# Matmuls with unread results between the units of the attention pipeline

### Which function is being tuned?

```python
def dsa_select_attend(q, qi, wi, k, v, ki, q_pos, k_pos, topk, rel_bias):
    causal = k_pos[None, :] <= q_pos[:, None]
    idx = jnp.einsum('thd,sd->ths', qi.astype(F32), ki.astype(F32))
    score = jnp.einsum('th,ths->ts', wi.astype(F32), jax.nn.relu(idx))
    score = jnp.where(causal, score, -jnp.inf)
    _, sel = lax.top_k(score, topk)
    ...
    logits = jnp.einsum('tgrd,tkgd->tgrk', qg, ks) * (ATT_HEAD_DIM ** -0.5)
    ...
    p = jax.nn.softmax(logits, axis=-1)
    o = jnp.einsum('tgrk,tkgd->tgrd', p, vs)
```

### Which lines change?

A function `warm(n)` issues n matmuls, each with the 128x128 identity as weights and 448 columns of keys as moving data, into columns 64 to 511 of bank 5, which nothing reads. It is called with 2 ahead of each score unit, 3 ahead of each value unit and 4 ahead of each `index_score`. When a group's denominators are complete and no new group is open, it either does nothing (within two slots of the completion) or first waits for VectorE's `on`; in value units it always goes on. While a group is open the fillers have neither start nor stop set.

```diff
+    den_open = []
+    den_done = []
+    slot_no = [0]
+
+    def warm(n):
+        if den_done and not den_open:
+            b, g, at = den_done[-1]
+            if slot_no[0] < at + 2:
+                return
+            pe.wait_ge(*E.on(b, g))
+        for i in range(n):
+            pe.matmul(k.ps[5][:, 64:512], lhsT=k.identb[:], rhs=k.kT[:, 0, 0:448], start=not den_open, stop=not den_open)
+
     def score(u):
         b, sc, hp = u
+        warm(2)
         x_free(("s",) + u)
...
         if jp == 0 and BGPOS[b, g]:
             pe.wait_ge(*E.on(*BG[BGPOS[b, g] - 1]))
+        if den_done and not den_open:
+            den_done[-1] = den_done[-1][0:2] + (-2,)
+        warm(3)
         pe.wait_ge(*E.l_ev(*u))
+        den_open.append((b, g))
...
         last.then_inc(*E.pv.up(b, g, jp))
+        if jp == (b + 2) // 2 - 1:
+            den_open.clear()
+            den_done.append((b, g, slot_no[0]))
...
     def index_score(b):
+        warm(4)
         x_free(("i2", b))
...
-        gs = gslot(n, it)
+        gs = slot_no[0] = gslot(n, it)
```

### Where does the old version spend its time?

One profiled execution on the slowest core, in us unless ns is written; L12 is line 12 of the kernel. 1 busy time (PEld: TensorE's weight loads), 2 busy tenths in 40 slices (PEclk: granted clock), 3 DMA queues, 4 the chain that ended last, 5 costly groups with the idle time before them and its releaser, 6 DMA issues.

```text
span 2972.7 us, 50269 instructions; the slowest of 8 cores (2929.9 to 2972.7 us)
## 1 busy us (share of the span) xinstructions
PE 2397.1 (81%) x16140; PEld 1221.0 (41%) x16140; DVE 1719.5 (58%) x3126; ACT 1213.0 (41%) x1840; POOL 640.1 (22%) x1088
## 2 busy tenths in 40 slices
PE   5884534667777789999998688887897885999999
PEld 3442322444455544444443233343443333444444
DVE  2556666787776543455457366565665663445546
ACT  2543359777787644211214233332432345221120
POOL 2652233322323320000002123222222224000000
PEclk9995555768898899999999799998999996999999
DMA  6212220333344372112200535336346325221102
GB/s 130 83 38 76 65 43 1 58 58 58 58 72 76 69 180 44 29 29 37 35 1 17 117 114 146 98 105 143 102 105 145 116 93 86 37 35 29 29 15 117
DMA packets 114907, 214.80 MB, mean 72 GB/s; under 512 B 8832, under 2 KB 47232, under 8 KB 114656
## 3 DMA queue, kind: packets, MB, share of 16 engines
q0 software_dynamic: 57536, 98.36, 19.5%
q1 hardware_dynamic: 57120, 113.23, 11.8%
HBM read 252.37 MB, written 49.17 MB: 101 GB/s over the span
## 4 chain that ended last, share of the span: by engine, by line
PE 60%; DVE 14%; issue 10%; ACT 7%; POOL 4%; DMA 4%; DVEq 1%; POOLq 0%; ACTq 0%; SPq 0%
PE psall L1376 16%; PE psall L1398 15%; PE psall L1680 5%; PE psall L1666 4%; PE psall L1769 3%; PE psall L1315 2%; ACT junk L946 2%; PE psall L743 2%; DVE QK L1918 2%; DVE t L1915 2%; DVE junk L1116 1%; PE psall L720 1%; DVE t L1916 1%; PE psall L1746 1%; PE psall L721 1%
## 5 line engine op out<-in xcount | busy, mean ns | idle before, releaser
L1398 PE MATMUL psall<-W,U 128*128 128x512 bf16 (+1 forms) x2176 | 476.2, 379 | 0.0
L1376 PE MATMUL psall<-HQ,W 128*128 128x512 bf16 (+1 forms) x2560 | 464.9, 344 | 11.2 <-DMA W<-w_mlp_in 11.2
L1424 ACT ACTIVATE R<-psall 128x512 bf16<-128x512 f32 (+1 forms) x320 | 160.3, 521 | 668.5 <-PE psall L1376 668.5
L1454 DVE TENSOR_TENSOR x<-x,psall 128x512 f32<-128x512 f32 (+1 forms) x544 | 371.8, 687 | 89.7 <-PE psall L1398 87.1
L1444 DVE TENSOR_TENSOR U<-R 128x512 bf16<-128x512 bf16 (+1 forms) x320 | 115.4, 377 | 367.5 <-ACT R L1424 367.5
L1376 PEld LDWEIGHTS psall<-HQ,W 128*128 128x128 bf16 x2560 | 217.5, 98 | 262.1 <-issue 23.6
L1398 PEld LDWEIGHTS psall<-W,U 128*128 128x128 bf16 (+1 forms) x2176 | 211.5, 99 | 252.3 <-issue 7.2
L1116 DVE TENSOR_SCALAR_CACHE_REDUCE junk<-acc,b_mid 128x640 bf16<-128x640 f32 (+6 forms) x168 | 236.8, 1409 | 21.3 <-POOL b_mid L991 7.9
L946 ACT ACTIVATE junk<-acc,b_mid 128x768 bf16<-128x768 f32 (+6 forms) x168 | 229.4, 1366 | 33.4 <-POOL b_mid L1001 23.9
L743 PE MATMUL psall<-Vall,pT 128*128 128x128 bf16 x1088 | 122.7, 230 | 74.5 <-ACT pT L912 55.9
L912 ACT ACTIVATE pT<-psall 128x1024 bf16<-128x1024 f32 (+1 forms) x144 | 140.0, 976 | 74.2 <-PE psall L723 37.6
(11 more groups left out here) (277 smaller groups left out, 4012.2 us busy)
## 6 DMA issues: line engine op xcount, KB each, us to landing
stb<-st_in SPq DMA_DIRECT2D x64, 512.0 KB, 4.7
r_s<-stb SPq DMA_DIRECT2D x64, 512.0 KB, 3.3
W<-w_mlp_in POOLq DMA_DIRECT2D x16, 1024.0 KB, 13.0
W<-w_mlp_out POOLq DMA_DIRECT2D x16, 1024.0 KB, 8.3
xs<-x_p SPq DMA_DIRECT2D x16, 512.0 KB, 4.2
x<-x_p SPq DMA_DIRECT2D x16, 512.0 KB, 8.8
RT<-rot SPq DMA_DIRECT2D x16, 512.0 KB, 5.2
y_p<-x SPq DMA_DIRECT2D x16, 512.0 KB, 2.6
```

The lines of the kernel that those rows point to most:

```text
L1376: last = pe.matmul(k.ps[u % 4][:, 0:n], lhsT=k.W1[fg % 3][:, kc, ffc * 128:(ffc + 1) * 128], rhs=k.HQ[:, kc, t0:t0 + n], start=(kc == 0), ...
L1398: last = pe.matmul(k.ps[4 + u % 4][0:n, :], lhsT=k.U[fg % 2][:, j, cols(c)], rhs=k.W2[fg % 3][:, j, half * 512:(half + 1) * 512], start=(j ...
L1424: act.activation(out=k.R[u % 2][:, 0:n], in_=k.ps[u % 4][:, 0:n], func=AF.Relu).then_inc(*E.u_r.up(l, fg, ffc, ti))
L1454: v.tensor_tensor(out=half_of(k, c, half), in0=half_of(k, c, half), in1=k.ps[4 + u % 4][0:rows(c), :], op=ALU.add).then_inc(*E.y_res.up(l, ...
```

### How fast was the old version?

| | |
|---|---|
| time, median of 3 runs | 2971.76 us |
| time of the profiled execution | 2973.78 us |
| its span (slowest core) | 2972.7 us |
| TensorE matmul busy | 2397.1 us, 81% |
| VectorE busy | 1719.5 us, 58% |
| ScalarE busy | 1213.0 us, 41% |
| mean granted TensorE clock, slowest core | 0.887 |
| chain that ended last: TensorE, VectorE, ScalarE | 60%, 14%, 7% |

### What was predicted before the run?

The prediction took TensorE not to be the attention stage's busiest engine until about 800 us, with ScalarE and VectorE bounding 400 to 550 us. It summed +25 - 20 - 25 = -20 us to 2950 us, range 2900 to 2995.

### What happened to the run time?

About level: a run takes 0.49% more time than it did.

The kernel with the fillers took 2986.85 us (median of 5) against 2973.47 us before: ratio 1.0049, 95% interval 1.0026 to 1.0072. It is half a per cent slower. That lies inside the predicted range, but on the other side of the forecast of 2950 us. In the profiled executions the slowest core's span was 2980.0 us against 2972.7 us. Medians are over all executions of a kernel; ratios, intervals and averages of cores leave out those in which the cores of a die showed a lower clock and the time was some per cent longer.

A forecast was written before the change was run, and what follows sets the result against it.

The forecast's parts named there:

- The price of the fillers, +25 us: From 800 to 1070 us, about 80 value units' fillers, 45 us, meet some 55 us of idle time; 25 us charged.
- The reading behind it: Attention stage: of 144 value units, 49 waited for exp, 55.9 us in all, and 95 found their data ready.
- The clock's gain after 550 us, -25 us: From 550 to 1070 us, at clock 0.8 to 0.9, real work shrinks by about 50 us, 25 of them counted.
- The clock's gain from 260 to 400 us, -20 us: Matmuls in a serial chain with VectorE: their 71 us become some 40 at full clock, 20 counted on the path.
- From 400 to 550 us nothing is won: In this stretch of the attention stage ScalarE and VectorE bound the slots, so the forecast counted no gain.
- The way to the other side: Fillers don't hold the clock up and stand before ready work at 0.37 us each: about 45 us more, 3015 us.
- The rivals that fell: Follow-up rivals: waits pulled forward cost most of 13 to 19 us; or instructions or weight loads cost 12 to 18 us.

### Why was the prediction wrong?

The kernel got slower by 0.49% where 0.7% faster was forecast, because the fillers, those in the last third of the attention stage above all, stand ahead of matmuls whose data are ready, and take more time there than the raised clock gives back. The stage is divided here by its 168 bisection steps, called slots. With fillers only from slot 96 on, that part of the stage became 16.5 us longer; with fillers only before slot 96, it became 1.2 us longer. With all of them the stage was 18.5 us longer on the mean core, of which 14.5 us from slot 96 on, and nothing behind it moved (1888.0 against 1888.4 us). Of the 38.5 us between the forecast of -20 us and this, the price of the fillers makes +31.7, an early gain that did not come +20, and a later gain larger than the one counted -13.1.

- **The price of the fillers, +25 us: the step that failed most.** I charged only the part from 800 us on, at 45 us of fillers with 20 of them in idle time. From slot 96 on (about 777 us) that was nearly right: fillers 53.1 us, idle time 22.2 us less, which leaves 30.9 us. But I had put the fillers in slots 48 to 96 (531 to 777 us) at nothing, with no more reason than that TensorE is not the busiest engine there. They took 46.3 us and replaced 20.5 us of idle time, which leaves 25.8 us. Together 56.7 us pushed real work back, where I had 25. Doubling the fillers from slot 96 on shows what they cost where little is left to pay them down: the second set took 47.7 us and cost 31.2 us.
- **The reading behind it.** I took it that 95 of the 144 value units found their data ready, since 49 waited for exp. Another 11 waited for VectorE's signal that the group before was normalized, 17.5 us in all, in this line of the kernel before:

```profile
PE psall L743 <- DVE onat L1157: 17.5, 11, 4.0
```

- **The clock's gain after 550 us, -25 us: right in kind.** The clock of one core rose from 0.77 to 0.87 between 550 and 800 us and from 0.89 to 0.94 after, and the real matmuls from slot 48 on took 38.1 us less on the mean core, where I had 50 less, 25 of them on the path. Not all 38.1 us are the clock: with fillers of 32 columns, at an unchanged clock, they read 10.5 us less as well. Together with the fillers: +56.7 - 38.1 = +18.6, the 18.5 us measured but for rounding.
- **The clock's gain from 260 to 400 us, -20 us: missed.** There TensorE alternates with VectorE over the 16 sample sequences: 16 transposes, VectorE's evacuation, 34 short matmuls. The clock rose from 0.51 to 0.67 and the real matmuls of slots 2 to 18 took 9.2 us less, but those slots shortened by 0.9 us. The transposes' starts spanned 1.28 us instead of 1.49 on average, the short ones 0.97 instead of 1.01, which is 4 us over 16 sequences. The rest of the saving lay off the chain. Of the 4 us, 2.3 went again at VectorE, which began its evacuation 0.70 us after the transposes' end instead of 0.56. With only the 4 fillers ahead of each group of 34, the clock in these slots reached 0.62, VectorE's delay was 0.65 us, and they shortened by 1.0 us. Why VectorE did not begin earlier, and what the score units' fillers add, stays open.
- **From 400 to 550 us nothing is won: right.** The clock rose from 0.53 to 0.72, and slots 21 to 45, where ScalarE is nearly always busy, kept their 107.5 us.
- **The way to the other side.** I had it that the clock would stay down and the fillers cost 45 us. The clock went up, and it was slower all the same. A raised clock is no proof of a gain: it buys back a share of the real work and is paid with the fillers' own columns.
- **The rivals that fell.** With the waits alone and no matmuls the kernel took 2972.19 against 2973.28 us. With 32 columns instead of 448 it took 2974.28 us. The waits are not the cause, and the number of instructions and weight loads is the smaller part: fillers less idle time came to 25.9 us with 32 columns and 79.2 us with 448.

The stage is 18.5 us longer in the two profiled executions, the median time only 13.4 us. The profiled execution before was a short one: 2947.5 us on the mean core, against 2952.5 us in 27 other executions of that kernel. Against these, the mean core of the kernel with fillers took 14.0 us more. So the true loss of the stage is nearer to 14 us, with the same cause.

### What carries over to other kernels?

A filler matmul is free only where TensorE would wait at that very point: put it behind a matmul whose successor waits for another engine, and not behind the wait. Before adding fillers to a stretch, compare two sums from the trace. The first is what the clock could give back at most: the real matmuls' time times the share that the clock lacks. The second is the fillers' time less the idle time that they fall into. In this stage, from the 48th of its 168 bisection steps on, the first was some 61 us (166.3 us at a clock of 0.777 and 216.7 us at 0.888), and the second 57 us. That looks like a draw, and it was a loss, because fillers lifted the clock less than half of the missing way, to 0.86 and 0.94: at most 38 us came back. So do not count on the whole first sum. Where TensorE was over three quarters busy the clock was near full already (0.85 to 0.91 here), so there was little to buy. And where another engine bounds the slots, a faster TensorE shortens nothing: with the clock up from 0.53 to 0.72, the slots in which ScalarE is nearly always busy kept their 107.5 us.

### What did the runs show of the hardware?

- 166 fillers in the first 48 of 168 bisection steps took 57.8 us and raised the clock of 50 us stretches on core 2 from about 0.5 to 0.6-0.8, while 260 fillers from step 96 on lifted it from 0.87 to 0.93 between 850 and 1070 us.
- Doubling the late fillers made TensorE 203.28 us busy of 220 and the clock still read 0.95, after 0.93 with the single set and 187.24 us busy.
- A filler of 32 columns held TensorE for 0.06 us on average (38.2 us for 620), against 0.25 us for one of 448 columns (157.2 us for 620): a fourteenth of the columns cost a quarter of the time.
